# Holding the last 43 weight chunks of an eight-core decoder step to two loads in the DMA queue

## What was changed

A load whose first chunk is one of the last 43 waits, besides the wait for its slot, until the load two places ahead of it in the stream has raised its landing semaphore by its full 16. `PLACE[n - 2]` holds that load's slot and how many loads that slot has then had. Nothing else is changed.

```diff
+IN_STEP = FFN1 + N_FFN - FT
...
-            for (name, at, chunks, width), (slot, old, _) in zip(LOADS[1:], PLACE[1:]):
+            for n, ((name, at, chunks, width), (slot, old, _)) in enumerate(zip(LOADS[1:], PLACE[1:]), 1):
                 c = chunks[0]
...
+                if c >= IN_STEP:
+                    before_last, _, times = PLACE[n - 2]
+                    sp.wait_ge(landed[before_last], 16 * times)
                 if c == N_CHUNKS - 1:
```

## The computation

```python
def trunk(x, ...):
    for layer in range(DEPTH):                       # DEPTH = 2
        u = rms_norm(x, norm_mix[layer])
        if layer % 2 == 0: y, (C, n, m) = mlstm_mixer(u, ...)
        else:              y, pbuf = pool_mixer(u, ...)
        x = x + y
        u = rms_norm(x, norm_ffn[layer])
        y, cbuf = conv_ffn(u, ...)                   # w_up: 2048 x 11008, w_down: 5504 x 2048
        x = x + y
    return rms_norm(x, norm_final), new states

def conv_ffn(u, buf, w_up, conv_w, conv_b, w_down):
    g, a = split(u @ w_up, 2)
    ext = concatenate([buf, g], axis=1)
    gc = conv_b + sum(conv_w[j] * ext[:, j:j + S] for j in range(3))
    return (silu(gc) * a) @ w_down, ext[:, -2:]
```

## Where the time went without the edit

| what | value |
|---|---|
| time, two runs | 1049.4 and 1067.71 us, median 1058.56 us |
| the profiled execution's own time | 1051.07 us |
| its span, slowest core (core 2) | 1049.0 us |
| spans of the 8 cores | 1037.5 to 1049.0 us |
| granted TensorE clock, dies 0 and 1 | 0.892 and 0.925 of full speed |
| TensorE matmuls, busy | 832.8 us (79%) |
| moved by DMA | 351.97 MB, mean 336 GB/s |
| median landing time of a 2 MB load into the ring | 32.5 us |
| last piece of DMA on the chain that ended last | from 994.82, 37.73 us, to 1032.55 |
| its last piece on ScalarE | the half of `y` at 1038.03, 0.72 us |
| from issue to landing, the two halves of `y` | 2.5 and 9.8 us |

### One profiled run, no edit

The page is one execution under the profiler, slowest core; times in us unless marked ns, Lnnn a source line. Parts: engine busy times, 40 slices in busy tenths (PEclk is TensorE's granted clock), DMA queues, the critical chain, the costliest instruction groups (busy, mean ns, idle before and its releaser), DMA issues.

```text
span 1049.0 us, 8829 instructions; the slowest of 8 cores (1037.5 to 1049.0 us)
## 1 busy us (share of the span) xinstructions
PE 832.8 (79%) x3759; PEld 336.3 (32%) x3759; DVE 140.4 (13%) x473; ACT 128.3 (12%) x262; POOL 7.4 (1%) x50
## 2 busy tenths in 40 slices
PE   6999999999999966776766677776766777767665
PEld 6868683222223321222222223221212222222221
DVE  3444210100102201012000003001111111200000
ACT  4532011200001101112100001011101011110000
POOL 0000000000000000000000000000000000000000
PEclk8999998888889999999899996988999889898997
DMA  9999999999999999999999999999999999999996
GB/s 240 334 340 340 335 341 342 317 345 345 334 336 339 338 345 344 344 340 345 339 344 343 343 345 341 345 341 339 344 343 343 344 345 341 342 344 340 342 337 232
DMA packets 33786, 351.97 MB, mean 336 GB/s; under 512 B 3816, under 2 KB 4209, under 8 KB 6097
## 3 DMA queue, kind: packets, MB, share of 16 engines
q1 hardware_dynamic: 33604, 351.15, 98.4%
q10 hardware_dynamic: 144, 0.26, 0.1%
HBM read 348.14 MB, written 3.31 MB: 335 GB/s over the span
## 4 chain that ended last, share of the span: by engine, by line
DMA 56%; PE 41%; DVE 1%; SPq 1%; ACT 0%; issue 0%; DVEq 0%
DMA ring<-in_pairs 50%; PE bank L463 28%; DMA ring<-in_singles 4%; PE bank L645 3%; PE bank L667 2%; DMA ring<-in_mix 2%; PE bank L727 2%; PE bank L728 1%; PE bank L729 1%; PE bank L768 1%; PE bank L586 0%; PE bank L528 0%; SPq L376 0%; PE bank L489 0%; PE bank L871 0%
## 5 line engine op out<-in xcount | busy, mean ns | idle before, releaser
L463 PE MATMUL bank<-ring,uT 128*64 128x512 f32 (+1 forms) x1352 | 341.4, 649 | 90.2 <-DMA ring<-in_pairs 82.2
L463 PE MATMUL bank<-ring,hT 128*64 128x512 f32 x568 | 151.4, 682 | 65.9 <-DMA ring<-in_pairs 65.4
L463 PEld LDWEIGHTS bank<-ring,uT 128*64 128x64 f32 x1352 | 98.3, 148 | 306.3 <-issue 186.6
L463 PEld LDWEIGHTS bank<-ring,hT 128*64 128x64 f32 x568 | 50.0, 154 | 164.7 <-issue 160.8
L463 PE MATMUL bank<-late_slots,uT 128*64 128x512 f32 (+1 forms) x296 | 73.8, 639 | 19.2 <-DMA late_slots<-in_pairs 15.7
L1342 DVE COPY gate_ext<-par_b 128x8 f32<-128x8 f32 (+1 forms) x22 | 3.7, 170 | 372.8 <-PE bank L783 348.5
L1050 ACT ACTIVATE tapped<-gate_ext,par_b 128x66 f32<-128x66 f32 x86 | 31.0, 431 | 172.8 <-DVE gate_ext L1344 172.8
L463 PEld LDWEIGHTS bank<-late_slots,uT 128*64 128x64 f32 x296 | 21.2, 147 | 68.0 <-issue 42.9
L1349 DVE SCALAR_TENSOR_TENSOR tapped<-gate_ext,par_b,tapped 128x66 f32<-128x66 f32 x172 | 38.0, 283 | 33.3 <-ACT tapped L1050 32.5
L727 PE MATMUL bank<-u_high,w_high 128*128 128x282 f32 x128 | 39.4, 308 | 0.2 <-DVE w_low L1095 0.2
L728 PE MATMUL bank<-u_low,w_high 128*128 128x282 f32 x128 | 38.1, 297 | 0.0
(11 more groups left out here) (216 smaller groups left out, 428.4 us busy)
## 6 DMA issues: line engine op xcount, KB each, us to landing
ring<-in_pairs SPq DMA_DIRECT2D x89, 2048.0 KB, 32.5
ring<-in_mix SPq DMA_DIRECT2D x47, 1024.0 KB, 25.6
late_slots<-in_pairs SPq DMA_DIRECT2D x17, 2048.0 KB, 33.0
ring<-in_singles SPq DMA_DIRECT2D x20, 1024.0 KB, 18.9
ring<-in_tails SPq DMA_DIRECT2D x6, 1536.0 KB, 28.5
early_slots<-in_mix SPq DMA_DIRECT2D x7, 1024.0 KB, 20.6
late_slots<-in_singles SPq DMA_DIRECT2D x7, 1024.0 KB, 20.2
late_slots<-in_mix SPq DMA_DIRECT2D x6, 1024.0 KB, 15.5
```

The source lines that it names most:

```text
L463: m = pe.matmul(out[TW * j:TW * j + TW, 0:rhs[j].shape[-1]], lhs[j], rhs[j], start=first, stop=last)
```

## A guess before measuring

It took DMA transfers as the bound. Store start 1034 + 9 + 1 us for y gave some 1044 against 1049.0; taking half to most of that, -4 us on the profiled 1051, it predicted 1047 us, range 1036 to 1060.

## Timing with the edit

Slower: a run takes 0.78% more time than it did.

The kernel became slower: 1057.9 us (median of 11 runs, 1054.2 to 1080.91) against 1050.3 us (median of 10). The ratio is 1.0078 with a 95% interval of 1.0054 to 1.0103, that is 8.2 us. The ratios, and the times without a ratio further down, leave out executions in which one die ran slowed. The profiled execution after took 1060.46 us; its slowest core is core 3 with a span of 1058.4 us, where before it was core 2 with 1049.0 us. The spans of the eight cores run from 1046.6 to 1058.4 us. The granted clock was the same, 0.893 and 0.924 on dies 0 and 1 after, 0.892 and 0.925 before.

The account below looks back on a forecast made before the run.

Parts of the forecast that it names:

- Transfers, not TensorE, bound this part: Where the change acts, DMA engines are fully busy at 344 GB/s while TensorE has idle time.
- The queue falls from some five loads to two: In the load stream, some five loads queued, 32.9 us from issue to landing, are cut to at most two.
- The slowest engine does not run dry: Loads: 6.1 us in front for a pair, about 3 for a single chunk; end near 1032.5, perhaps 1 to 2 us earlier.
- a quickest store of 2.5 us: The quicker half of y takes 2.5 us from issue to landing, set against the load still in front.
- Engines in step let the last big store, 2 MB of states, land in 6 to 10 us instead of 17: At the end, the states' store, 17.2 us with a few late engines working alone, should take nearer 6 to 10 us.
- The later issue of that store: The states' store follows the later last load and small stores, so it starts near 1034 instead of 1030.65.
- The strongest way to the other side: Each of the 24 held loads leaves the engines dry for 1 us: about 1075 us; slower by over 2% had 0.11.

## Afterwards

### Why the prediction was wrong

The forecast was a small gain, 4 us off a profiled time of 1051 us; measured were 8.2 us more. Two steps failed: that the last big store would land sooner once the engines are in step, and that pausing the engines that are ahead costs nothing at the single chunks.

**The main cause.** The hold cost 8.2 us in two places, behind the last load and in the stream of loads. Behind the last load, the two stores of `pool_u`, 23 rows each, put 46 packets, 7.3 us, on one DMA engine. Before, the engines were 9 us apart, and on three of eight cores this engine had stored these rows by the time the last load landed; now all engines reach the stores at once, and the rows end 4.9 to 7.7 us after the last load on every core. In the stream, one load of 1 MB in front of a new one is too little. With the 23 rows stored as 16 and 7, and nothing else changed, the held kernel stood at 1.0010 of the kernel before instead of 1.0078; with each load held to the one three places ahead, and nothing else changed, at 1.0031. How the 8.2 us divide is known only roughly. The medians of the traces give 5.1 us behind the last load and 3.2 us in the stream. Whole runs give 3.5 us (the store's edit takes 7.1 us off the held kernel and 3.6 us off the kernel before) and 4.6 us (the two kernels with the edited store), uncertain by about 3 and 2 us by their intervals. So each part is a few microseconds, and which is the larger is not shown.

**Transfers, not TensorE, bound this part: right.** The DMA engines were fully busy at some 340 GB/s before, the granted clock did not change, and every change of the time followed the transfers.

**The queue falls from some five loads to two: right.** A pair landed 13.1 us after its issue instead of 32.9 us.

**The slowest engine does not run dry, so the loads end where they ended, perhaps 1 to 2 us earlier, as paused engines leave bandwidth to the late ones: the conclusion was wrong for the single chunks, nearly right for the pairs.** For a pair there were about 6 us in front of a new load. The pairs took 111.5 us after the first held one, against 110.7 before (medians over the cores; two cores of the profiled execution lost 5 to 7 us, and in the held kernel with the edited store no core did, 110.7 to 112.6 us; why is open).

For a single chunk the estimate had 3 us in front, set against a quickest store of 2.5 us, and called that enough. For the slowest engine it nearly was. But a load is issued only when that engine has finished the load two places ahead, and by then the others can be through with the next one too. On core 3 the last pair had landed on its last engine at 1025.52, while the first engine had finished even the single behind it at 1024.18. The next single was issued at 1025.58, and its first packet started at 1027.36, 1.8 us later. In the packets one late engine goes from the single to the next one without a pause, at 1027.61; the engines that were ahead had stood idle for some 3 us. Nor did the late ones take up what was left free: from 1024.50 to 1027.25 the core moved 45 GB/s, and 374 GB/s once all engines ran again. The forecast put this pause at no cost, even at a small gain. The single chunks took 15.3 us instead of 12.9, and three places ahead brought the whole stream back from 134.2 to 130.1 us. How the loss arises on cores with a smaller gap than core 3 is not shown.

**Engines in step let the last big store, 2 MB of states, land in 6 to 10 us instead of 17: wrong, and the whole forecast gain hung on this step.** A DMA share of 0.33 in the last 14 us was read as a few engines that had fallen behind in the stream. On that core, the slowest before, the store had landed on 15 engines by 1041.2 us and on the sixteenth at 1047.9: one engine had more to do. After, the store took 17.3 us, and on every core its last engine came 4.2 to 8.0 us after the 15th, where before this was 0.3 to 6.7 us. Being in step did not shorten this, it uncovered it: from the last half chunk to the landing of the store the median core took 13.9 us instead of 8.8. With the rows in two pieces the store landed in 9.9 us, inside the forecast, yet the kernel only came level with the one before, as the loads ended later.

That a store of 23 rows lies on one engine agrees with the Trainium skill, page "DMA: Bandwidth & Descriptors", section "Why a DMA increments its semaphore by 16 and not by 1": a transfer is split over the largest number of engines, at most 16, that divides the size of the slowest dimension on both its sides, here the row count. By that rule 23 rows go to one engine, 16 rows to sixteen and 7 rows to seven. The traces agree: the 46 packets stand in one line, and with the rows in two pieces the engines count up the semaphore of the small stores 111 times instead of 67; the 44 more are 2 x (16 + 7) in place of 2 x 1.

**The later issue of that store was counted, at 3 us, and cost little by itself.** It was issued at 1040.15 on core 3, more than 9 us later than on the slowest core before. In the held kernel with the rows in two pieces it was also issued late, 4.9 us after the last half chunk's issue on the slowest core, and landed 7.4 us after the last half chunk; without a hold and with the same two pieces it was 6.6 us.

**The strongest way to the other side** was given as every held load leaving the engines dry for 1 us, some 1075 us. Engines do run dry, but at the few single chunks and not at every load, and the whole stream lost 3 to 5 us and not 24.

### What to carry to other kernels

Before engines are put in step or a queue is shortened, look at what stands behind the last load, engine by engine: work that is uneven over the engines is hidden by their drift and shows in full once they finish together. Here a last stretch with a DMA share near one sixteenth was one engine's list, and a store with an awkward row count, 23, made it; cutting it into 16 rows and a rest took 3.6 us off the kernel without a hold and 7.1 us off the held one. A hold that waits for a landing on all engines must be judged by the engines that are ahead, and by the smallest load in the list: while the slowest engine still works on the load in front, the others may have finished it, and here 1.8 us went by from the issue of a load to its first packet. With two loads of 2 MB in the queue nearly nothing was lost, with two of 1 MB it was.

### What the runs showed of the hardware

- The DMA engines of one core can drift far apart while the queue is deep. On core 5 before, one load landed over 2.9 us at 48 us, 7.3 us at 255 us and 11.9 us at 1008 us, though a load gives each engine the same bytes. On core 3 after, the hold brought this from 8.0 to 2.6 us within one load.
- The engines that were ahead paused for that, and at this load it cost little: on core 3 the DMA share was 0.84 from 880 to 900 us, before the first held load, and yet that load landed 7.1 us after the one before it, against 6.3 us on the same core before.
- An issue can itself take long when much is queued: on core 3 before, with several loads still queued, the issue of the store `c_prompt` took 8.33 us, and 1.17 us on the same core after.
